# Six seven-product blocks behind groups 39 to 54 of the down projections' second half, in place of five behind 40 to 52

## The chip, the cores and the metric

One core of one Trainium2 chip runs the whole program. The metric is the device time of one execution in microseconds (us), the median of several executions. Float32 matrices are multiplied on TensorE (PE); VectorE (DVE), ScalarE (ACT) and GpSimd (POOL) prepare operands and finish results, and SyncE (SP) issues most of the DMAs.

## The reference

Two layers. Each takes the residual stream x (256 tokens, 2048 features) through a token mixer with its projections and a layer norm, and then through a gated FFN with a causal convolution over three tokens, again with a layer norm:

```python
def conv_ffn(x, w_gate, w_up, conv_w, conv_b, w_down):
    g = x @ w_gate
    u = x @ w_up
    ...
    return (jax.nn.silu(gc) * u) @ w_down

y = conv_ffn(x, w_gate[l], w_up[l], conv_w[l], conv_b[l], w_down[l])
x = layer_norm(ALPHA * x + y, ln2_g[l], ln2_b[l])
```

What is changed lies in the last product, the hidden matrix h (256 x 5632) times w_down (5632 x 2048), once per layer.

## The kernel before

Every weight and every activation is split into a high and a low part (`whi`, `wlo`; the two parts of `hT`), and a product is three matmuls: high by high, high by low, low by high. ACT makes a high part by a copy (L721, function `split_hi`), DVE the low part by a subtraction (L1011, `split_lo`).

**Groups and the ring.** The down projection is cut into groups: 256 rows of w_down by 512 of its columns, 512 KB, one DMA from SP (L498) into a slot of the ring `raw`. The ring has six slots, so the load of group n waits until PE has used group n - 6. A group is 12 matmuls of 128 x 512: two token tiles, two row tiles, three matmuls each (`rows_times_chunk`, L1557 to L1559). The four column chunks are taken one after the other; each half of the projection is two chunks. There are 22 row pairs.

**Seven-product blocks.** For some row pairs the two groups of a half (chunk 2 and chunk 3, say) aren't computed as groups. A block takes the pair's 256 rows and the 1024 columns of the half, and forms the 2 by 2 block product from seven products in place of eight: 21 matmuls (L1738 to L1740, `set_of_products`) in place of 24. Its weights come by two more DMAs of 512 KB (`sraw`, L550), which SP issues once PE has made the second and the fourth product of the block before. DVE adds up factors (L1213, L1217, L1219), ACT makes high parts (`shi`, L806), DVE low parts (`slo`, L1228). There is one buffer for all blocks. Sums over the left operand are made once per layer for six pairs (`forms`) and used by both halves. The table `SETS_AT` says behind which group a block runs: six blocks in the first half, five in the second, three groups apart there. With five the second half has 34 groups and the projection 66 (0 to 65).

**What follows the last block.** Three groups later by its own program, DVE folds the products into the residual stream, one part behind each low split: `y_chunk` (L1076), then `add_products` parts 0, 1 and 2 (L1094/L1095; L1097/L1098 with the statistics L1112; L1100/L1101), and frees PSUM banks 4 to 7. POOL waits for the end of the last block and then loads the second layer norm's gain and bias, each spread over all partitions (`lnb2` over `mix`, L696 and L697, 1 MB each). In the last layer ACT copies these in six pieces into PSUM (`gain_or_bias`, L778), from group `GB_AT` on, `GB_STEP` pieces behind each high split; the first waits for the banks that DVE frees after part 2.

**The end of a projection.** The last five groups (`SKEW`, function `skewed_end`) are taken tile by tile: first the six matmuls of each for token tile 0, then those of tile 1, the last two of these cut in halves of 256 columns (L1612 to L1615), so that the layer norm of tile 0 can begin early. Before each of the five, in the pass over tile 0, PE waits for that group's low part (`lo_done`).

```python
if n in SET_AFTER:
    set_of_products(layer, SET_AFTER.index(n))
...
summed = SETS_AT[half][-1] + 3
if n == summed:
    y_chunk(layer, 1, 2 * half, in_banks(2 * half))
```

Of the kernel before, what the change touches and what calls it, by code (L numbers as in the profile page):

```python
# [46 lines left out]
OUT_ENDS = [OUT_STARTS[c] + OUT_LENGTHS[c] for c in range(NC_OUT)]  # L47
BASE_FFN = OUT_ENDS[-1]
BASE_DOWN = BASE_FFN + 2 * NC_FF * GC
SETS_AT = ((8, 12, 16, 20, 24, 28), (40, 43, 46, 49, 52))  # L50
SETS = [(half, i) for half in range(2) for i in range(len(SETS_AT[half]))]
SET_AFTER = [SETS_AT[half][i] for half, i in SETS]
SET_LOAD = [-1] + SET_AFTER[:-1]
HALF_GROUPS = [2 * (GD - len(a)) for a in SETS_AT]
DOWN = sum(HALF_GROUPS)
DOWN_ENDS = [HALF_GROUPS[0] // 2, HALF_GROUPS[0], HALF_GROUPS[0] + HALF_GROUPS[1] // 2, DOWN]
PREPARED = len(SETS_AT[0])
FORM_STEP = [a - 1 for a in SET_AFTER]
# [13 lines left out]
def down_group(n):  # L72

    c = next(c for c in range(NC_OUT) if n < DOWN_ENDS[c])
    first = (0, *DOWN_ENDS)[c]
    return c, n - first, n - first + len(SETS_AT[c // 2])

# [174 lines left out]

PAIRS = 2 * NC_FF
POOL_PIECE = NC_OUT - 1
GB_AT, GB_STEP = 60, 1
GAIN_BANKS, BIAS_BANKS = (4, 5, 6), (7, 0, 1)
ROWS_AT = 128
MASKS = 16 * 3
# [2 lines left out]
def program(nc, x, x_t, w_in, lb_t, a_norm_w, c_sinks, w_out, ln1_g, ln1_b, w_gate, w_up, par_t,  # L261
# [4 lines left out]
    with ctx:  # L266
# [183 lines left out]
        def third_form(pair):  # L450

            if pair < len(SETS_AT[1]):
                return hT[:, GK * pair, :, P:SEQ]
# [1535 lines left out]
```

## Time and profile before

| | |
|---|---|
| median of 3 runs | 2206.3 us (2206.0 to 2206.33) |
| the profiled execution | 2205.56 us |
| its span, first to last instruction | 2203.6 us |
| PE busy | 2189.4 us, 99% |
| DVE busy | 1582.8 us, 72% |
| ACT busy | 1077.7 us, 49% |
| DMA, mean | 191 GB/s |
| granted TensorE clock, mean | 0.999 |

The profiled execution lies 0.74 us under the median, and 1.96 us of it lie outside the span. A busy PE is not a PE at its peak: a matmul's row is as long as its way through the array, and the next begins before it ends. So the time is in the distances between starts. Layer 0's down projection runs from 866 us, layer 1's from 1962 us.

### The profile page before, as it was taken

What the parts mean: (1) busy time and instruction counts of PE and PEld (TensorE: products, weight loads), DVE (VectorE), ACT (ScalarE), POOL (GpSimd) and SP (SyncE); (2) the same over time, 40 slices, a digit from 0 to 9 for tenths busy, and PEclk for the clock granted to TensorE, in tenths of its full rate; (3) what the DMA queues carried; (4) which work ended last, traced back from release to release, by engine and by line L of the source; (5) the groups of instructions that cost most, each with busy time, mean ns of one, the idle gap of its engine ahead of it and who ended that gap; (6) DMA issues with size and microseconds to landing.
All of it is one profiled execution on the core that took longest, in us unless ns stands there. A gap on an engine that the chain in (4) does not pass through costs nothing.

```text
span 2203.6 us, 28552 instructions
## 1 busy us (share of the span) xinstructions
PE 2189.4 (99%) x11340; PEld 1876.3 (85%) x11340; DVE 1582.8 (72%) x2020; ACT 1077.7 (49%) x1353; POOL 249.4 (11%) x250
## 2 busy tenths in 40 slices
PE   9999999999999999999999999999999999999998
PEld 7888888888888888888888888888888888888886
DVE  6656688776666666887785566897866676668877
ACT  5444565444444444544454455554444444445444
POOL 1751010220000000000008410102200000000001
PEclk9999999999999999999999999999999999999999
DMA  8655565666666666666665554756666666666665
GB/s 278 198 163 162 154 238 161 184 188 188 189 190 191 191 191 211 201 201 200 214 192 169 166 161 148 246 161 185 190 191 189 188 188 191 190 211 205 197 207 174
DMA packets 207654, 420.95 MB, mean 191 GB/s; under 512 B 13056, under 2 KB 15136, under 8 KB 206496
## 3 DMA queue, kind: packets, MB, share of 16 engines
q1 hardware_dynamic: 204656, 406.37, 60.0%
q0 software_dynamic: 2432, 12.22, 1.5%
q8 instruction: 90, 1.47, 0.3%
q10 hardware_dynamic: 432, 0.52, 0.1%
q14 instruction: 44, 0.36, 0.0%
HBM read 416.97 MB, written 2.10 MB: 190 GB/s over the span
## 4 chain that ended last, share of the span: by engine, by line
PE 98%; DVE 1%; DMA 0%; ACT 0%; issue 0%; POOLq 0%; POOL 0%; SPq 0%; DVEq 0%
PE ps L1671 29%; PE ps L1675 15%; PE ps L1559 14%; PE ps L1557 14%; PE ps L1558 14%; PE ps L1738 2%; PE ps L1740 2%; PE ps L1739 2%; PE ps L1602 1%; PE ps L1845 1%; PE ps L1819 1%; PE ps L1796 1%; PE ps L1717 0%; PE ps L1716 0%; PE ps L1718 0%; DMA raw<-in_w_in_dram 0%
## 5 line engine op out<-in xcount | busy, mean ns | idle before, releaser
L1011 DVE TENSOR_TENSOR wlo<-raw,whi 128x1024 fp32r<-128x1024 f32 x711 | 894.9, 1271 | 441.5 <-ACT whi L721 436.0
L721 ACT ACTIVATE whi<-raw 128x1024 fp32r<-128x1024 f32 x711 | 740.9, 1057 | 625.0 <-DMA raw<-in_w_up_dram 219.5
L1671 PE MATMUL ps<-xT,whi 128*128 128x512 f32 x2816 | 657.3, 390 | 0.0
L1671 PEld LDWEIGHTS ps<-xT,whi 128*128 128x128 f32 x2816 | 522.4, 188 | 104.5 <-ACT qkT L742 0.4
L1675 PEld LDWEIGHTS ps<-xT,wlo 128*128 128x128 f32 x2816 | 350.5, 192 | 7.5
L1675 PE MATMUL ps<-xT,wlo 128*128 128x256 f32 x2816 | 352.8, 283 | 0.0
L1557 PE MATMUL ps<-whi,xT 128*128 128x512 f32 x872 | 350.1, 402 | 0.0
L1559 PE MATMUL ps<-whi,xT 128*128 128x512 f32 x872 | 340.4, 390 | 0.0
L1558 PE MATMUL ps<-wlo,xT 128*128 128x512 f32 x872 | 339.6, 389 | 0.0
L1557 PE MATMUL ps<-whi,hT 128*128 128x512 f32 x520 | 202.3, 389 | 0.0
L1558 PE MATMUL ps<-wlo,hT 128*128 128x512 f32 x520 | 202.3, 389 | 0.0
L1559 PE MATMUL ps<-whi,hT 128*128 128x512 f32 x520 | 202.3, 389 | 0.0
L1559 PEld LDWEIGHTS ps<-whi,xT 128*128 128x128 f32 x872 | 163.6, 188 | 35.2
L1558 PEld LDWEIGHTS ps<-wlo,xT 128*128 128x128 f32 x872 | 164.0, 188 | 32.0
L1557 PEld LDWEIGHTS ps<-whi,xT 128*128 128x128 f32 x872 | 163.9, 188 | 31.9 <-issue 0.2
L429 POOL TENSOR_TENSOR spare<-spare 128x1 f32<-128x1 f32 x6 | 6.2, 1033 | 1202.7 <-PE ps L1740 1149.1
L806 ACT ACTIVATE shi<-sraw 128x1024 fp32r<-128x1024 f32 (+1 forms) x66 | 78.5, 1203 | 104.0 <-DMA sraw<-in_w_down_dram 64.0
L1558 PEld LDWEIGHTS ps<-wlo,hT 128*128 128x128 f32 x520 | 97.6, 188 | 20.4
L1559 PEld LDWEIGHTS ps<-whi,hT 128*128 128x128 f32 x520 | 97.6, 188 | 20.2
L1557 PEld LDWEIGHTS ps<-whi,hT 128*128 128x128 f32 x520 | 97.6, 188 | 20.1
L590 POOL TENSOR_TENSOR xres<-xres,lnb 128x512 f32<-128x512 f32 x32 | 53.9, 1685 | 314.5 <-PE ps L1675 261.1
L1228 DVE TENSOR_TENSOR slo<-sraw,shi 128x1024 fp32r<-128x1024 f32 (+1 forms) x66 | 88.7, 1398 | 0.7
(273 smaller groups left out, 1809.4 us busy)
## 6 DMA issues: line engine op xcount, KB each, us to landing
raw<-in_w_gate_dram SPq DMA_DIRECT2D x176, 512.0 KB, 4.0
raw<-in_w_up_dram SPq DMA_DIRECT2D x176, 512.0 KB, 3.9
raw<-in_w_in_dram SPq DMA_DIRECT2D x175, 512.0 KB, 3.7
raw<-in_w_down_dram SPq DMA_DIRECT2D x132, 512.0 KB, 3.7
raw<-in_w_out_dram SPq DMA_DIRECT2D x52, 512.0 KB, 3.7
sraw<-in_w_down_dram SPq DMA_DIRECT2D x44, 512.0 KB, 5.5
oraw<-in_w_out_dram SPq DMA_DIRECT2D x12, 512.0 KB, 5.0
xres<-in_x_dram POOLq DMA_DIRECT2D x4, 512.0 KB, 5.1
```

What stands on the lines that cost most here:

```text
L590: ins = pool.tensor_tensor(xres[:, t, cols], xres[:, t, cols], lnb1[:, a, cols], (ALU.mult, ALU.add)[a])
L721: act.activation(whi[:, s, :, :], raw[:, s, :, :], ACT.Copy).then_inc(hi_done, 1)
L806: act.activation(shi[:, slots, :], sraw[:, slots, :], ACT.Copy).then_inc(set_hi, 1)
L1011: dve.tensor_tensor(wlo[:, s, :, :], raw[:, s, :, :], whi[:, s, :, :].bitcast(F32), ALU.subtract)\
L1228: dve.tensor_tensor(slo[:, slots, :], sraw[:, slots, :], shi[:, slots, :].bitcast(F32), ALU.subtract).then_inc(set_lo, 1)
L1557: pe.matmul(ps[:, bank, :], hi, whi[:, s, kk, :], start=start and kk == 0, stop=False)
L1558: pe.matmul(ps[:, bank, :], hi, wlo[:, s, kk, :], start=False, stop=False)
L1559: ins = pe.matmul(ps[:, bank, :], lo, whi[:, s, kk, :], start=False, stop=stop and kk == GK - 1)
L1671: return pe.matmul(ps[:, bank, :], whi[:, s, kk, m * P:(m + 1) * P], xT[:, kt, :, :].rearrange("p a s -> p (a s)"), start=kt == 0, stop=kt ...
L1675: return pe.matmul(ps[:, bank, 0:SEQ], wlo[:, s, kk, m * P:(m + 1) * P], xT[:, kt, 0, :], start=False, stop=False, skip_group_check=True)
L1738: pe.matmul(ps[:, bank, :], hi, shi[:, s, :], start=fresh, stop=False)
L1739: pe.matmul(ps[:, bank, :], hi, slo[:, s, :], start=False, stop=False)
```

## The change

The table gets a sixth block in the second half and begins it one group earlier; the distance of three groups stays. The second half then has 32 groups, the projection 64 (0 to 63), and the last block stands behind group 54. The copies of gain and bias begin at group 61, two pieces behind each split.

```diff
-SETS_AT = ((8, 12, 16, 20, 24, 28), (40, 43, 46, 49, 52))
+SETS_AT = ((8, 12, 16, 20, 24, 28), (39, 42, 45, 48, 51, 54))
-GB_AT, GB_STEP = 60, 1
+GB_AT, GB_STEP = 61, 2
```

DVE at the end of layer 1's down projection, before (the low splits of groups 53 to 65 among the parts of the summing; `x6` is six in a row):

```order
L1011 TENSOR_TENSOR wlo<-raw,whi 128x1024 [waits hi_done] x3
L1076 SCALAR_TENSOR_TENSOR xres<-xres,ps 128x512 [waits set_used,pe_used]
...
L1100 TENSOR_TENSOR xres<-xres,ps 128x512
L1101 TENSOR_TENSOR xres<-xres,ps 128x2x512 [waits dve_link]
L1011 TENSOR_TENSOR wlo<-raw,whi 128x1024 [waits dve_link,hi_done]
L1011 TENSOR_TENSOR wlo<-raw,whi 128x1024 [waits hi_done] x6
L1275 TENSOR_TENSOR xres<-xres,ps 128x512 [waits first_tile]
```

And now (the splits are those of groups 55 to 63):

```order
L1011 TENSOR_TENSOR wlo<-raw,whi 128x1024 [waits hi_done] x3
L1076 SCALAR_TENSOR_TENSOR xres<-xres,ps 128x512 [waits set_used,pe_used]
...
L1100 TENSOR_TENSOR xres<-xres,ps 128x512
L1101 TENSOR_TENSOR xres<-xres,ps 128x2x512 [waits dve_link]
L1011 TENSOR_TENSOR wlo<-raw,whi 128x1024 [waits dve_link,hi_done]
L1011 TENSOR_TENSOR wlo<-raw,whi 128x1024 [waits hi_done] x2
L1275 TENSOR_TENSOR xres<-xres,ps 128x512 [waits first_tile]
```

The summing keeps its place behind the last block, but three splits are left behind it in place of seven, and they are groups 61, 62 and 63, the last three of the tile-by-tile end.

ACT at the same place, before (from the high split of group 60; L778 are the copies into PSUM):

```order
L721 ACTIVATE whi<-raw 128x1024 [waits pe_used,raw_in4]
L778 ACTIVATE ps<-mix 128x512 [waits psum_free4,h_full,ln2_in]
L721 ACTIVATE whi<-raw 128x1024 [waits pe_used,raw_in5]
L778 ACTIVATE ps<-mix 128x512 [waits psum_free5]
L721 ACTIVATE whi<-raw 128x1024 [waits pe_used,raw_in0]
L778 ACTIVATE ps<-mix 128x512 [waits psum_free6]
```

And now (from the split of group 61):

```order
L721 ACTIVATE whi<-raw 128x1024 [waits pe_used,raw_in3]
L778 ACTIVATE ps<-mix 128x512 [waits psum_free4,h_full,ln2_in]
L778 ACTIVATE ps<-mix 128x512 [waits psum_free5]
L721 ACTIVATE whi<-raw 128x1024 [waits pe_used,raw_in4]
L778 ACTIVATE ps<-mix 128x512 [waits psum_free6]
L778 ACTIVATE ps<-mix 128x512 [waits psum_free7]
```

Two copies now stand ahead of each of the splits of groups 62 and 63, and the first waits for the bank that DVE frees behind L1101.

## Rows read from the trace of the kernel before

**Rows 1.** The page: busy time by engine, and the chain that ended last

```profile
PE 2189.4 (99%) x11340; PEld 1876.3 (85%) x11340; DVE 1582.8 (72%) x2020; ACT 1077.7 (49%) x1353; POOL 249.4 (11%) x250
...
PE 98%; DVE 1%; DMA 0%; ACT 0%; issue 0%; POOLq 0%; POOL 0%; SPq 0%; DVEq 0%
```

**Rows 2.** Waits of PE's weight loads, 1962 to 2204 us (total, times, longest)

```profile
PEld ps L1738 <- DVE slo L1228: 0.3, 1, 0.3
```

**Rows 3.** Timeline of PE, layer 1: start us, us, engine, line, operation

```profile
2102.33 0.39 PE L1738 MATMUL ps<-shi,hT 128*128 128x512 f32 x1
...
2107.09 0.39 PE L1557 MATMUL ps<-whi,hT 128*128 128x512 f32 x1
...
2115.25 0.39 PE L1738 MATMUL ps<-shi,hT 128*128 128x512 f32 x1
...
2141.09 0.39 PE L1738 MATMUL ps<-shi,hT 128*128 128x512 f32 x1
...
2158.96 0.39 PE L1557 MATMUL ps<-whi,hT 128*128 128x512 f32 x1
```

**Rows 4.** Layer 0: PE's first group behind the last block; DVE; ACT

```profile
1062.76 0.39 PE L1557 MATMUL ps<-whi,hT 128*128 128x512 f32 x1
...
1076.73 5.83 DVE L1011 TENSOR_TENSOR wlo<-raw,whi 128x1024 fp32r<-128x1024 f32 x5 [0.43 <-DVE xres L1101]
...
1073.76 1.06 ACT L721 ACTIVATE whi<-raw 128x1024 fp32r<-128x1024 f32 x1 [10.82 <-DMA raw<-in_w_down_dram]
```

**Rows 5.** Timeline of DVE, layer 1, last block to norm; bracketed: idle before, releaser

```profile
2149.76 1.23 DVE L1213 TENSOR_TENSOR sraw<-sraw 128x1024 f32<-128x1024 f32 x1 [3.17 <-DMA sraw<-in_w_down_dram]
...
2152.47 4.03 DVE L1228 TENSOR_TENSOR slo<-sraw,shi 128x1024 fp32r<-128x1024 f32 x3
...
2159.83 1.27 DVE L1076 SCALAR_TENSOR_TENSOR xres<-xres,ps 128x512 f32<-128x512 f32 x2
...
2169.50 1.22 DVE L1011 TENSOR_TENSOR wlo<-raw,whi 128x1024 fp32r<-128x1024 f32 x1
...
2171.36 1.22 DVE L1101 TENSOR_TENSOR xres<-xres,ps 128x1024 f32<-128x1024 f32 x1
2173.01 4.76 DVE L1011 TENSOR_TENSOR wlo<-raw,whi 128x1024 fp32r<-128x1024 f32 x4 [0.43 <-DVE xres L1101]
```

**Rows 6.** Timeline of ACT, layer 1, over the same stretch

```profile
2153.44 5.79 ACT L721 ACTIVATE whi<-raw 128x1024 fp32r<-128x1024 f32 x6
2171.22 1.06 ACT L721 ACTIVATE whi<-raw 128x1024 fp32r<-128x1024 f32 x1 [12.00 <-DMA raw<-in_w_down_dram]
...
2173.47 0.58 ACT L778 ACTIVATE ps<-mix 128x512 f32<-128x512 f32 x1
2173.99 1.04 ACT L721 ACTIVATE whi<-raw 128x1024 fp32r<-128x1024 f32 x1
2174.94 0.58 ACT L778 ACTIVATE ps<-mix 128x512 f32<-128x512 f32 x1
```

**Rows 7.** POOL's and SP's issues; then DMA load by stretch (share, GB/s last)

```profile
2159.91 0.59 POOL L696 DMA_DIRECT2D mix<-in_ln_g_dram  x1
...
2161.87 0.37 SPq L498 DMA_DIRECT2D raw<-in_w_down_dram  x1
...
1030.00:1045.00 15.00, 15.00 (x68) 12.43 (x67) 11.84 (x11) 8.15 (x9) 0.00 (x0) 1.00 0.62 199
...
2166.00:2173.00 7.00, 7.00 (x32) 5.81 (x31) 6.44 (x7) 1.56 (x2) 0.00 (x0) 1.00 0.96 334
```

**Rows 8.** The page: DMA issues of the ring's loads (KB each, median us to landing)

```profile
raw<-in_w_down_dram SPq DMA_DIRECT2D x132, 512.0 KB, 3.7
```

**Rows 9.** Layer 0, the shortest passage: PE's block begins, DVE's next L1213

```profile
1019.18 0.39 PE L1738 MATMUL ps<-shi,hT 128*128 128x512 f32 x1
...
1027.24 1.23 DVE L1213 TENSOR_TENSOR sraw<-sraw 128x1024 f32<-128x1024 f32 x1 [2.31 <-DMA sraw<-in_w_down_dram]
```

**Rows 10.** The turn of the layers: busy and share of each engine, granted clock

```profile
1096.00:1106.00 10.00, 9.29 (x67) 8.10 (x66) 8.03 (x19) 7.12 (x13) 3.24 (x6) 1.00 0.81 278
```

## The prediction

> **What bounds the kernel now.** I read the page first: PE is busy 99% of the span and makes up 98% of the chain that ended last [rows 1]. So a matmul saved is time saved, as long as PE never waits. Then the waits of PE: in the whole of layer 1's down projection there is one, 0.3 us, in the middle of the fifth block of the second half [rows 2]. Then the timeline of PE for what a matmul costs. The row says 0.39 us, but that is its length; from the first group behind a block to the next block are 36 matmuls, 2107.09 to 2115.25, so one costs 0.2267 us and a group of 12 costs 2.72; the 21 of a block, 2102.33 to 2107.09, cost 4.76 at the same pace [rows 3].
>
> The third thing to see is how thin the cover is at the end of the projection. Call E the moment at which PE begins the first group behind the last block: 2158.96 in layer 1 and 1062.76 in layer 0 [rows 3, 4]. DVE goes from the block's low parts through three splits straight into the summing at E + 0.87, and its last piece, L1101, ends at 2172.58, E + 13.62. Only then comes the next low split, at E + 14.05, done at E + 15.27 [rows 5]. Before the change this is group 59. ACT's high splits show a second delay: six groups in a row at 2153.44 (53 to 58), then 12.00 us of waiting for the load of 59, which is used from 2171.22, E + 12.26 [rows 6]. That load was issued at 2161.87, right behind the 2 MB of gain and bias from 2159.91, and the DMA engines were 0.96 busy at 334 GB/s from 2166 to 2173, where a stretch between blocks shows 0.62 and 199 [rows 7]. It took 9.3 us, to E + 12.2, where the median is 3.7 [rows 6, 7, 8]. PE wants group 59 at E + 6 x 2.72 = E + 16.32, so today the margin is 1.05 us. In layer 0 it is much the same: the low split begins at 1076.73, E + 13.97, and, as five of them take 5.83 us, 1.15 us apart, the first is done at about E + 15.2 [rows 4].
>
> **The change part by part.** *Saved.* Per layer two groups go and one block comes: 24 matmuls less, 21 more. Three by 0.2267 us by two layers is **1.36 us less**. The Trainium skill, "TensorE: Matmul & The Clock Gate", section "Back-to-back issue gap", states about 131 ns per matmul of 512 columns in a sustained stream; by that figure six matmuls would be worth 0.79 us, and the sum below 3.9 us in place of 3.3. The trace has 0.2267 us for the very instructions, so the measured pace is used.
>
> *Added, and hidden.* DMA bytes don't change: two loads of the ring go, two of `sraw` come, all 512 KB. ACT and DVE lose two splits and gain a block's work, some 5 us of DVE per layer. In the steady stretch that is covered: with blocks three groups apart the period is 12.92 us [rows 3]; DVE's work in it runs from the start of L1213 at 2149.76 to the end of its third split at 2159.83, 10.1 us [rows 5]. The first block moves one group earlier, into a stretch where DVE and the loads are done well before PE; I cost that at nothing. What the period can't take is a late load: SP issues the second `sraw` load 12 x 0.2267 = 2.72 us after a block begins, and DVE needs 2152.47 - 2149.76 = 2.7 us and, at a pace of 1000 columns in 1.15 us, the 2.9 us of the first two of the three low parts until it has what PE wants 1.36 us into the block [rows 5]: 4.3 us before PE's start. So the load may take 12.92 - 2.72 - 4.3 = 5.9 us. From issue to DVE's start the eight cases of the trace took 5.34 us (block at 1019.18, DVE at 1027.24) to 5.95 us (2141.09 and 2149.76), and the longest is the one with PE's 0.3 us [rows 2, 3, 5, 9]. There are five such passages per layer now, not four: 0 to 0.3 us more each, and I take 0.
>
> *Added, and not hidden.* The last block moves two groups on in the numbering, from 52 to 54, but the projection ends at 63, not at 65. The tile-by-tile end began eight groups behind E, at E + 21.76; now it begins four groups behind E. DVE's order is the same (three splits, the summing with three splits in it), so the split done at about E + 15.2 is that of group 61. PE reaches it much sooner: groups 55 to 58 take 4 x 2.72 = 10.88, and 59 and 60 six matmuls each, 1.36: **PE wants group 61 at E + 13.60**. The low part of 60, E + 2169.50 - 2158.96 + 1.22 = E + 11.76, is in time for E + 12.24.
>
> Layer 0: 61 is ready at E + 15.20, a wait of 1.60 us. 62 is ready at E + 16.35 and 63 at E + 17.50, and PE, at 1.36 us a group, wants them at 16.56 and 17.92. **1.60 us lost.**
>
> Layer 1: 61 is ready at E + 15.27. But ACT now copies gain and bias between the splits. After the high split of 61, at E + 13.3, the first copy waits for the banks that DVE frees between L1101 and its next split, until about E + 14.05. Copies start 0.52 us apart from what follows them and a split 0.95 [rows 6]: two copies, 14.05 and 14.57, the high split of 62 from 15.09 to 16.15, its low part at about 17.4; two copies, the high split of 63 from 17.08 to 18.14, its low part at 19.4. PE: 61 from 15.27 to 16.63, 62 from 17.4 to 18.76, 63 from 19.4 to 20.76. Without waits it would be through at E + 4 x 2.72 + 5 x 1.36 = E + 17.68. **3.08 us lost.** In both layers the norm behind follows the first token tile and only shifts; DVE's and ACT's rows before it have gaps.
>
> The sum is 1.60 + 3.08 - 1.36 = **3.3 us slower**. Against the profiled execution, 2205.56 us, that is 2208.9; the median of the runs shown lies 0.74 higher, so I forecast **2209.6 us**, 0.15% more. A measurement of this kernel tells about 0.2%, 4.4 us, from no change: under 2201.9 is faster, over 2210.7 slower, so this counts as the same.
>
> **Bounds of the lost time.** It can't be under 0. The two ends of the summing's start come from the load's time: at 5.34 us rather than the 5.70 and 5.95 of the two last blocks, DVE would be 0.4 to 0.6 us earlier in each layer, which makes 3.8 us lost, not 4.7, a net of +2.4. At the other end, in layer 1 ACT's high split of 61 has only 0.3 us to spare against DVE, so a load that lands a microsecond later costs 0.7 there and about 0.3 in layer 0 where it lands earlier today: +4.3.
>
> **The rivals.**
>
> *The cover holds* (chance 0.14 with partial forms of it). PE waits in neither tail, or hardly: 2204.9 to 2207.9 us. For it speaks that PE waited nowhere in these tails before; against it the margin of 1.05 us, where the change takes 2.7 us away.
>
> *Slower by over 0.2%: the loads behind the gain and bias come later than DVE* (0.17). Place: `raw` for groups 61 to 63. The price is one for one from the point at which the high split of 61 starts after E + 12.6 (DVE's last sum less the split); today's starts are E + 12.26 in layer 1 and 1073.76, E + 11.0, in layer 0 [rows 4, 6]. The lost time has to grow from 4.68 to 5.77 us to cross the bound; with loads 1.5 us later it grows by 1.2 and 0.8, to 2211.6 us. For it: 0.96 of the DMA engines in use. Against: the same bytes are in flight as before.
>
> *The blocks starve* (0.05). A load of 6.3 us rather than 5.6 at each of ten passages costs 0.4 us each: 2213.6 us. One of eight passages crossed the limit, and by little.
>
> *The clock falls in the waits* (0.02). At the turn of the layers PE stops for 0.71 us in all of 1096 to 1106 and the granted clock stays 1.00, the level of 2.4 GHz [rows 10]; no row shows a stop of 1.6 us. At 1.2 GHz the seven microseconds of tile 1 would take up to 14 in one layer: 2216.6 us. The Trainium skill, "TensorE: Matmul & The Clock Gate", says in "HAM oscillation" that idle gaps of PE can put it back to half rate; the rows shown decide nothing on gaps of this size.
>
> **How the numbers follow.** The forecast, waits in both tails with 3.0 to 5.7 us lost, has 0.62: 2207.9 to 2210.6, likeliest 2209.6. Range: the low end takes in half of the first rival, 2206.0; the high end goes to 2212.0, past the second rival's figure, and leaves out starved blocks and a fallen clock. Slower by over 0.2%: 0.17 + 0.05 + 0.02, less what of the second rival stays under the bound, 0.22. Faster by over 0.2% would need more than three times the matmuls saved: 0.01. Same: 0.77.
>
> **What would show it.** PE: 6 matmuls less; first matmul of the third group of the tile-by-tile end preceded by some 1.6 us in both layers, the waits put down to `wlo` (L1011); in layer 1 two more, about 0.8 and 0.6 us. DVE's L1101 ends near E + 13.6. ACT's first copy waits for DVE. If PE waits in layer 1 only once, the copies weren't the cause of the rest and 1.5 us of my sum are wrong; if the tails show no waits, the step that PE overtakes DVE is wrong; if waits stand within the blocks, the passage is what I mis-sized.

## The result, and the profile after

The changed kernel takes 2210.12 us in the median of 22 runs (2208.56 to 2211.06), the kernel before 2206.13 us in 22 runs (2205.08 to 2207.55). The ratio is 1.0018, with a 95% interval of 1.0012 to 1.0024: 4.0 us slower, where 3.3 were forecast. The profiled executions are 2209.4 and 2205.56 us, 3.84 us apart, and what follows is the account of these 3.84 us.

The first rows are from the page of the changed kernel's profile: busy time and instructions; the chain that ended last; and two rows of the costliest groups, where the last column is the idle time ahead of the instructions and what ended it:

```profile
PE 2189.6 (99%) x11334; PEld 1874.6 (85%) x11334; DVE 1590.7 (72%) x2028; ACT 1080.5 (49%) x1355; POOL 245.6 (11%) x250
...
PE 96%; DVE 3%; DMA 1%; issue 0%; ACT 0%; POOLq 0%; POOL 0%; DVEq 0%; PEld 0%; ACTq 0%
...
L1557 PE MATMUL ps<-whi,hT 128*128 128x512 f32 x504 | 196.5, 390 | 3.0 <-DVE wlo L1011 3.0
...
L1557 PEld LDWEIGHTS ps<-whi,hT 128*128 128x128 f32 x504 | 94.6, 188 | 24.3 <-DVE wlo L1011 4.8
```

Six matmuls are gone (11334 for 11340), and PE is still busy 99%. But PE's share of the chain is 96%, for 98% in [rows 1], the rest having gone to DVE and DMA, and matmuls of the down projection's groups now wait for DVE's low splits: 4.8 us by the weight loads, which come first after a wait, 3.0 us by the matmuls. The kernel before had no such wait. The busy share of PE doesn't show it, since 4 us are 0.2% of the span.

Where do the waits stand? The waits of the weight loads in layer 1's down projection (total, times, longest), which answer to the single row of [rows 2]:

```profile
PEld ps L1557 <- DVE wlo L1011: 2.9, 3, 1.4
PEld ps L1738 <- DVE slo L1228: 0.6, 2, 0.3
```

The same in layer 0:

```profile
PEld ps L1557 <- DVE wlo L1011: 1.9, 1, 1.9
PEld ps L1738 <- DVE slo L1228: 0.7, 2, 0.4
```

One wait for a low split in layer 0 and three in layer 1, as forecast. The timeline of PE in layer 1, from the first group behind the last block (E is now 2171.20) to the tile-by-tile end:

```profile
2171.20 0.39 PE L1557 MATMUL ps<-whi,hT 128*128 128x512 f32 x1
...
2184.57 0.39 PE L1559 MATMUL ps<-whi,hT 128*128 128x512 f32 x1
2185.98 0.50 PE L1557 MATMUL ps<-whi,hT 128*128 128x512 f32 x1 [1.02 <-DVE wlo L1011]
2186.32 0.40 PE L1558 MATMUL ps<-wlo,hT 128*128 128x512 f32 x1
...
2187.85 0.50 PE L1557 MATMUL ps<-whi,hT 128*128 128x512 f32 x1 [0.22 <-DVE wlo L1011]
...
2189.84 0.50 PE L1557 MATMUL ps<-whi,hT 128*128 128x512 f32 x1 [0.33 <-DVE wlo L1011]
...
2195.40 0.28 PE L1612 MATMUL ps<-whi,hT 128*128 128x256 f32 x1
```

The three rows with a bracket are the first matmuls of groups 61, 62 and 63. The bracket counts idle time from the modelled end of the last matmul, so it understates the loss; distances between starts give it whole. Without waits the halved matmuls (L1612) begin 4 x 2.72 + 5 x 1.36 + 3 x 1.36 = 21.76 us behind E. Here they begin at E + 24.20, 2.44 us late. Each restart also has its own small price: the first matmul has 0.50 us for 0.39, and the next starts 0.34 behind it, not 0.23. In layer 0 there is one wait. DVE's splits from that of 61 on, PE's first matmul of 61, and the first of the halved matmuls:

```profile
1087.68 4.63 DVE L1011 TENSOR_TENSOR wlo<-raw,whi 128x1024 fp32r<-128x1024 f32 x4 [0.43 <-DVE xres L1101]
...
1088.96 0.50 PE L1557 MATMUL ps<-whi,hT 128*128 128x512 f32 x1 [1.48 <-DVE wlo L1011]
...
1097.27 0.28 PE L1612 MATMUL ps<-whi,hT 128*128 128x256 f32 x1
```

E is 1073.72 there, so the halved matmuls begin at E + 23.55, 1.79 us late.

DVE in the same tail of layer 1, answering to [rows 5]:

```profile
2168.11 3.49 DVE L1011 TENSOR_TENSOR wlo<-raw,whi 128x1024 fp32r<-128x1024 f32 x3
2171.52 1.28 DVE L1076 SCALAR_TENSOR_TENSOR xres<-xres,ps 128x512 f32<-128x512 f32 x2
...
2183.05 1.22 DVE L1101 TENSOR_TENSOR xres<-xres,ps 128x1024 f32<-128x1024 f32 x1
2184.70 1.23 DVE L1011 TENSOR_TENSOR wlo<-raw,whi 128x1024 fp32r<-128x1024 f32 x1 [0.43 <-DVE xres L1101]
2186.57 1.22 DVE L1011 TENSOR_TENSOR wlo<-raw,whi 128x1024 fp32r<-128x1024 f32 x1 [0.65 <-ACT whi L721]
2188.56 1.22 DVE L1011 TENSOR_TENSOR wlo<-raw,whi 128x1024 fp32r<-128x1024 f32 x1 [0.76 <-ACT whi L721]
```

And ACT, answering to [rows 6]:

```profile
2181.43 1.06 ACT L721 ACTIVATE whi<-raw 128x1024 fp32r<-128x1024 f32 x1 [9.64 <-DMA raw<-in_w_down_dram]
2184.44 1.12 ACT L778 ACTIVATE ps<-mix 128x512 f32<-128x512 f32 x2 [1.95 <-DVEq L1106]
2185.50 1.04 ACT L721 ACTIVATE whi<-raw 128x1024 fp32r<-128x1024 f32 x1
2186.45 1.10 ACT L778 ACTIVATE ps<-mix 128x512 f32<-128x512 f32 x2
2187.49 1.04 ACT L721 ACTIVATE whi<-raw 128x1024 fp32r<-128x1024 f32 x1
```

The low split of 61 starts right behind the summing, at 2184.70, and PE's first matmul of 61 stands 0.05 us behind its end. The splits of 62 and 63 each wait for ACT (0.65 and 0.76 us), which had the high part of 61 long before, stood 1.95 us until DVE freed the banks, and then put two copies ahead of each split. So the account of the profiled executions is:

| | us |
|---|---|
| six matmuls less | -1.36 |
| tail of layer 0 | +1.79 |
| tail of layer 1 | +2.44 |
| waits inside blocks, 0.78 in place of 0.25 | +0.53 |
| ahead of the first block of layer 0, where nothing was changed | +0.40 |
| sum | 3.80 of 3.84 |

The waits inside blocks are counted by starts too: how much longer than 4.76 us the 21 matmuls of a block take, with the step into them. They scatter from one trace to the next (see the section on the prediction), so their +0.53 is that of this pair and not a settled price.

### The profile page after: what moved, and what is told of

Read it like the earlier page. It is cut to its first block, busy times and chain, and to the rows that moved or that the text cites. A ratio compares the mean times of both kernels' runs of the same rounds, so it can differ in the third digit from the quotient of the medians.

```text
span 2207.4 us, 28552 instructions
## 1 busy us (share of the span) xinstructions
PE 2189.6 (99%) x11334; PEld 1874.6 (85%) x11334; DVE 1590.7 (72%) x2028; ACT 1080.5 (49%) x1355; POOL 245.6 (11%) x250
## 4 chain that ended last, share of the span: by engine, by line
PE 96%; DVE 3%; DMA 1%; issue 0%; ACT 0%; POOLq 0%; POOL 0%; DVEq 0%; PEld 0%; ACTq 0%
PE ps L1671 29%; PE ps L1675 15%; PE ps L1557 13%; PE ps L1559 13%; PE ps L1558 13%; PE ps L1738 2%; PE ps L1739 2%; PE ps L1740 2%; PE ps L1602 1%; PE ps L1845 1%; DVE wlo L1011 1%; PE ps L1819 1%; PE ps L1796 1%; DMA sraw<-in_w_down_dram 0%; PE ps L1717 0%; PE ps L1718 0%
## 5 line engine op out<-in xcount | busy, mean ns | idle before, releaser
L1557 PE MATMUL ps<-whi,hT 128*128 128x512 f32 x504 | 196.5, 390 | 3.0 <-DVE wlo L1011 3.0
L1559 PE MATMUL ps<-whi,hT 128*128 128x512 f32 x504 | 196.1, 389 | 0.0
L1558 PE MATMUL ps<-wlo,hT 128*128 128x512 f32 x504 | 196.1, 389 | 0.0
L806 ACT ACTIVATE shi<-sraw 128x1024 fp32r<-128x1024 f32 (+1 forms) x72 | 85.5, 1203 | 117.9 <-DMA sraw<-in_w_down_dram 71.1
L1557 PEld LDWEIGHTS ps<-whi,hT 128*128 128x128 f32 x504 | 94.6, 188 | 24.3 <-DVE wlo L1011 4.8
L1559 PEld LDWEIGHTS ps<-whi,hT 128*128 128x128 f32 x504 | 94.6, 188 | 19.8
L1228 DVE TENSOR_TENSOR slo<-sraw,shi 128x1024 fp32r<-128x1024 f32 (+1 forms) x72 | 96.7, 1398 | 0.8
```

The lines of the kernel that those rows point to most:

```text
L806: act.activation(shi[:, slots, :], sraw[:, slots, :], ACT.Copy).then_inc(set_hi, 1)
L1228: dve.tensor_tensor(slo[:, slots, :], sraw[:, slots, :], shi[:, slots, :].bitcast(F32), ALU.subtract).then_inc(set_lo, 1)
L1557: pe.matmul(ps[:, bank, :], hi, whi[:, s, kk, :], start=start and kk == 0, stop=False)
L1558: pe.matmul(ps[:, bank, :], hi, wlo[:, s, kk, :], start=False, stop=False)
L1559: ins = pe.matmul(ps[:, bank, :], lo, whi[:, s, kk, :], start=False, stop=stop and kk == GK - 1)
```

## The experiments

Each kernel was timed in 11 runs beside the kernel before, which gave 2205.7 to 2206.2 us. The intervals of these ratios are about 0.0009 to either side, some 2 us, so the waits in the traces, counted as above, carry the finer verdicts. A trace is one execution of each kernel.

**e1_last52: six blocks, but two groups more between the last of them and the end.** Against the changed kernel:

```diff
-SETS_AT = (..., (39, 42, 45, 48, 51, 54))
+SETS_AT = (..., (37, 40, 43, 46, 49, 52))
```

> Six blocks as in the change, but all two groups earlier, behind 37 to 52, so that the tile-by-tile end begins six groups behind the last block and not four. Theory (the distance from the last block to the end costs the time): PE wants the low part that follows the summing at E + 16.3 and has it at about E + 15.2, so the waits in both tails vanish (1.8 and 2.4 us in the changed kernel's trace) and the six saved matmuls of 1.36 us stand: about 2205.3 us, 0.3 to 1 us under the kernel before, with 0.2 to 0.8 us of waits inside the blocks. Rival (the sixth block's own work on DVE, ACT and DMA costs the time): no better than 2208.

Measured: 2204.86 us (2204.03 to 2205.78), ratio 0.9992 (0.9983 to 1.0001). In both layers the halved matmuls begin at E + 27.2, exactly six groups and eight half groups: no wait in either tail. Timeline of DVE there in layer 1, where E is 2163.67:

```profile
2175.53 1.22 DVE L1101 TENSOR_TENSOR xres<-xres,ps 128x1024 f32<-128x1024 f32 x1
2177.18 4.63 DVE L1011 TENSOR_TENSOR wlo<-raw,whi 128x1024 fp32r<-128x1024 f32 x4 [0.43 <-DVE xres L1101]
```

The split behind the summing starts at E + 13.5, no earlier than in the changed kernel. But it is now the one of group 59, wanted at E + 16.3. So six blocks as such don't cost the 4 us; the distance of the last from the end does. The waits inside blocks are 0.71 us here for 0.25 before. The medians are 1.38 us apart, in the direction forecast, though the interval doesn't exclude no change. The profiled executions are only 0.70 apart: 1.36 less for the matmuls, 0.46 more inside blocks, and 0.19 more ahead of the first block. So the time agrees with the saving, but doesn't show the whole of it.

**e2_five_late: no sixth block, but the last one as near the end as in the change.**

```diff
-SETS_AT = (..., (39, 42, 45, 48, 51, 54))
-GB_AT, GB_STEP = 61, 2
+SETS_AT = (..., (44, 47, 50, 53, 56))
+GB_AT, GB_STEP = 63, 2
```

> Five blocks as before the change, but behind 44 to 56 of 66 groups, so that four groups lie between the last block and the tile-by-tile end, as in the changed kernel; copies from group 63 on, two at a time. No sixth block, so no matmul is saved. Theory: the tails wait as in the change, 1.8 us in layer 0 and 2.4 to 3.1 in layer 1: about 2210.3 us, 4.2 over the kernel before. Rival (the sixth block costs the time): 2206.1, as before.

Measured: 2210.66 us (2210.14 to 2211.22), ratio 1.0018 (1.0009 to 1.0027). The tails lose 1.91 us in layer 0 and 2.97 in layer 1 (halved matmuls at E + 23.67 and E + 24.73). With five blocks the waits inside them are 0.99 us. So the tails lose as much as in the change, and more, without a sixth block: with e1 the two halves of the change are told apart.

**e3_copies_last: all copies of gain and bias behind the last split.**

```diff
-GB_AT, GB_STEP = 61, 2
+GB_AT, GB_STEP = 63, 6
```

> The changed kernel with all six copies of gain and bias behind the high split of the last group, 63, so that none stands ahead of a split. Theory: layer 1 waits once, for the low part of 61, 1.2 to 1.6 us, and no more for 62 and 63; layer 0 stays at 1.8; about 2209.3 us, 0.8 under the changed kernel. The copies end near E + 19.3, before the norm of tile 0 needs them. Rival (the copies do not matter): 2210.1 with three waits in layer 1. Second rival (the copies now delay the norm): over 2210.5.

Measured: 2209.02 us (2207.51 to 2210.25), ratio 1.0011 (1.0002 to 1.002). Layer 1 waits for a low split once and loses 1.46 us in its tail (E + 23.22), as much as layer 0 (1.48, E + 23.24). ACT in layer 1, where E is 2170.49:

```profile
2183.20 1.06 ACT L721 ACTIVATE whi<-raw 128x1024 fp32r<-128x1024 f32 x1 [0.25 <-DMA raw<-in_w_down_dram]
2184.16 3.18 ACT L778 ACTIVATE ps<-mix 128x512 f32<-128x512 f32 x6
...
2191.58 0.29 ACT L754 ACTIVATE lns<-mv,eps 128x1 f32<-128x1 f32 x1 [2.73 <-DVE mv L1293]
```

The six copies are done at 2187.3 and ACT then waits 2.73 us for DVE's statistics, so they cost nothing here. The second and third wait of layer 1 are the copies'; the first, common to both layers, is not.

**e4_ln2_late: the loads of gain and bias out of the way, in layer 0.** POOL, ahead of the two loads:

```diff
+if layer == 0:
+    wait_groups(pool, layer, BASE_DOWN + 59)
 carry_wait(pool, 3)
```

> The changed kernel, but in layer 0 the loads of gain and bias wait until PE has done group 58, some 11 us later, so that the ring's loads of groups 61 to 63 no longer run beside 2 MB. Theory (DVE's summing decides, not the loads): the load of 61 lands in about 4 us, ACT makes its high part 4 us sooner, and PE's wait in layer 0 stays at 1.6 to 1.9 us; the time stays at 2210.1. Rival (the loads behind gain and bias decide): the wait in layer 0 goes, 2208.3.

Measured: 2210.51 us (2209.89 to 2211.61), ratio 1.0018 (1.0009 to 1.0027). The first of the ring's loads behind the block (that of 61) now lands in 3.9 us, not 7.5 as in the changed kernel. The timeline of ACT and of DVE in layer 0, where E is 1075.52 (the kernel's lines are two further on):

```profile
1082.32 1.06 ACT L723 ACTIVATE whi<-raw 128x1024 fp32r<-128x1024 f32 x1 [6.53 <-DMA raw<-in_w_down_dram]
...
1087.92 1.22 DVE L1103 TENSOR_TENSOR xres<-xres,ps 128x1024 f32<-128x1024 f32 x1
1089.57 3.50 DVE L1013 TENSOR_TENSOR wlo<-raw,whi 128x1024 fp32r<-128x1024 f32 x3 [0.43 <-DVE xres L1103]
```

ACT has the high part of 61 at E + 7.9, six microseconds before DVE turns to it, and PE waits as before: its weight loads show one wait of 2.0 us for the low split in layer 0, and by starts the tail loses 1.89 us. The late loads, which the waits of ACT make so visible (10 to 12 us), cost nothing: ACT would have stood there anyway.

**e5_last53: the step between.**

```diff
-SETS_AT = (..., (39, 42, 45, 48, 51, 54))
+SETS_AT = (..., (38, 41, 44, 47, 50, 53))
```

> The step between the change and e1_last52: six blocks behind 38 to 53, five groups between the last block and the tile-by-tile end. Theory: the low part behind the summing is now that of group 60, wanted at E + 13.6 + 1.36 = E + 14.96 and ready at E + 14.7 to 15.3: 0 to 0.3 us of waiting in layer 0; in layer 1 the copies ahead of the split of 63 add 0.5 to 1.2 us. Sum about 1.3 us over e1_last52: 2206.2, between the two (2205.4 to 2207.2). Rival (each group of distance is worth the same, 1 us per layer and group): 2207.5.

Measured: 2204.96 us (2203.63 to 2205.24), ratio 0.9994 (0.9985 to 1.0003). The tails lose 0.22 us in layer 0 and 0.39 in layer 1 (E + 24.70 and E + 24.87 for 24.48). The loss isn't in proportion to the distance: nothing at 52, 0.6 us at 53, 4.2 at 54. The time is 1.2 us under what I expected, and below the range I gave. The 0.5 to 1.2 us for the copies didn't come: with one more group of 2.72 us ahead, only the split of 63 still waited for ACT, 0.37 us, and PE wanted it later. And the blocks lost nothing in this trace (0.03 us), where e1 lost 0.71, which hides the 0.61 us of the tails: the two spans are equal.

**e6_sum_late: in layer 0, the last part of the summing behind the last split.**

```diff
-                    if n == summed + 3:
+                    if n == (DOWN - 1 if layer == 0 and half == 1 else summed + 3):
                         add_products(layer, 1, 2 * half, 2)
                         free_products()
```

> The changed kernel, but in layer 0 the last part of the summing (part 2, 1.9 us) and the freeing of its banks come behind the low split of the last group, 63, and not ahead of that of 61. Theory (DVE's order delays 61): the split of 61 then starts when ACT has its high part, E + 11.5, and is done at E + 12.8, before PE wants it at E + 13.6; the wait in layer 0 goes whole, 1.8 us, layer 1 keeps its 2.4: 2208.3 us. Rival (the part only moves its delay to the norm behind it, since DVE has it to do in any case): 2210.

Measured: 2208.04 us (2206.8 to 2209.41), ratio 1.0008 (0.9999 to 1.0017). DVE in layer 0, where E is 1073.71:

```profile
1083.86 1.22 DVE L1011 TENSOR_TENSOR wlo<-raw,whi 128x1024 fp32r<-128x1024 f32 x1
1085.33 3.88 DVE L1011 TENSOR_TENSOR wlo<-raw,whi 128x1024 fp32r<-128x1024 f32 x3 [0.24 <-ACT whi L721]
1089.12 0.68 DVE L1100 TENSOR_TENSOR xres<-xres,ps 128x512 f32<-128x512 f32 x1
1089.84 1.22 DVE L1101 TENSOR_TENSOR xres<-xres,ps 128x1024 f32<-128x1024 f32 x1
```

The split of 61 starts at E + 11.6, and the halved matmuls at E + 21.76: the tail of layer 0 loses nothing. Layer 1, left as it was, loses 2.75. The same work in another order, and the wait is gone. Nor does the part move its delay to the norm, as the rival had it: DVE begins the norm at 1092.63, where it did so at 1093.39 in the changed kernel, and from the halved matmuls of layer 0 to the first block of layer 1 it is 891.3 us in both.

**e7_sraw_first: do a block's loads get through sooner ahead of the ring's?** Against e1_last52, SP's order within a step:

```diff
-                    load(w_down, layer, 0, BASE_DOWN + n, pair * GK, c * CW)
                     if n - RING in SET_LOAD:
...
+                    load(w_down, layer, 0, BASE_DOWN + n, pair * GK, c * CW)
```

> e1_last52 with SP's order changed: the two loads of a block's weights are issued ahead of the ring's load of the same step, not behind it. Theory (the waits inside blocks come from the time of those loads, which share the DMA engines with the ring's load): from the second load's issue to DVE's start 4.5 to 5.2 us in place of 5.3 to 6, no waits inside blocks, 2204.4 us, 0.2 to 0.8 under e1_last52. Rival (the length is the loads' own): the same as e1_last52, 2204.9, with waits of 0.1 to 0.4 us inside blocks.

Measured: 2204.85 us (2204.17 to 2206.14), ratio 0.9993 (0.9985 to 1.0002), the same as e1_last52. The page's row of these loads, first of e1_last52:

```profile
sraw<-in_w_down_dram SPq DMA_DIRECT2D x48, 512.0 KB, 5.7
```

and of e7_sraw_first:

```profile
sraw<-in_w_down_dram SPq DMA_DIRECT2D x48, 512.0 KB, 4.6
```

In the median a load is 1.1 us shorter. But from the second load's issue to DVE's start the ten passages take 4.4 to 6.05 us, where e1_last52 has 5.3 to 6.01: the middle moves and the worst case doesn't, and only the worst case makes PE wait. Layer 1 shows no wait inside blocks, layer 0 two. That sharing with the ring's load of the same step makes the waits is not borne out, neither by the time nor by the longest passages; what makes the long cases stays open. They have a favourite place: in layer 0, in six of the seven traces with six blocks (all but e5), the largest wait inside blocks is in the second block of the half, 0.25 to 1.7 us. No run tests why.

**e8_four_apart: the kernel before, its five blocks further apart.** Against the kernel before:

```diff
-SETS_AT = (..., (40, 43, 46, 49, 52))
+SETS_AT = (..., (36, 40, 44, 48, 52))
```

> The kernel before with its five blocks of the second half four groups apart, behind 36, 40, 44, 48 and 52, the last where it was. Theory (blocks three apart leave a load 5.9 us, and the loads take 5.3 to 6): the period is 15.6 us, the load may take 8.6, PE waits nowhere inside these blocks, where the kernel before shows 0.2 and 0.3 us, and DVE is through with the last block's low parts earlier; 2205.9 us, too little under 2206.2 to be told by the time, so the trace's waits decide. Rival (the waits inside blocks are PE's or the semaphores' own): the same 0.1 to 0.3 us per layer remain.

Measured: 2207.81 us (2207.34 to 2208.27) beside 2205.72 for the kernel before, ratio 1.0009 (1.0 to 1.0018): 2.1 us slower, which I hadn't expected; the interval just touches no change. Waits of the weight loads in layer 0 (layer 1 has the same):

```profile
PEld ps L1738 <- DVE slo L1228: 0.8, 1, 0.8
PEld ps L1738 <- issue: 0.5, 1, 0.5
```

And PE at the first block of the half in layer 0:

```profile
995.30 0.39 PE L1559 MATMUL ps<-whi,hT 128*128 128x512 f32 x1
996.04 0.50 PE L1738 MATMUL ps<-shi,hT 128*128 128x512 f32 x1 [0.35 <-DVE slo L1228]
...
997.80 0.47 PE L1738 MATMUL ps<-shi,hT 128*128 128x512 f32 x1
```

Both waits are in the first block, behind group 36, 1.03 us per layer by starts, so the two layers account for the 2.1 us. DVE comes to that block straight from the first half's summing (the block's L1213 starts at 992.05 without a pause), so it is too early there, much as 54 is too late: in both places the summing stands ahead of what PE wants. That the summing is the cause here is read from this order; no run moves it. The four blocks behind the first show no wait in either layer. So the part of the expectation on blocks four apart held, and the time went to a place that the kernel before doesn't use.

## Why the prediction was right

- *What bounds the kernel, and the saving.* Right. PE's starts are 0.2267 us apart here as before, and the account closes with six matmuls at that pace. e1_last52, which has six blocks and no wait in the tails, is 1.38 us under the kernel before in the medians and 0.70 in the profiled pair, where more waits inside blocks take the rest; the first is so near 1.36 by luck.
- *PE wants 61 at E + 13.60, DVE's split is done at about E + 15.2.* Right. In layer 0 the split was done at E + 15.2 and the tail lost 1.79 us, of which I had 1.60; the rest is the price of the restart, some 0.1 us, and the 0.06 us from the split's end to the first matmul, which I hadn't counted. That it is DVE's order is shown by e6 (the order alone removes it), and that it isn't the ring's loads by e4.
- *Layer 1, 3.08 us.* The mechanism was right, the size was 0.64 too high in the profiled run: 2.44 us. Two terms of the sum were mis-sized, each by about half of that. The first is the start of the summing. I took it from the last block of the kernel before, whose load had taken 5.95 us; this time the last block's load took 5.4 us and DVE began at E + 0.32, not E + 0.87, and so ended L1101 at E + 13.07. I had that as a bound (0.4 to 0.6 us earlier) and it went to that end. e2_five_late shows the other end, 2.97. The second is the copies. Their two waits were forecast at about 0.8 and 0.6 us; in starts they are 0.37 and 0.49, each with 0.11 of restart. I had let the first copy begin 0.43 us behind the end of L1101, together with DVE's next split; it began 0.17 behind it (2184.27 and 2184.44 in the rows above), and so ACT's split of 62 began at E + 14.30, not E + 15.09. e3 removes these two waits and leaves the first.
- *The passages between blocks, which I took at 0.* Wrong by half a microsecond. The waits inside blocks are 0.78 us in the changed kernel for 0.25 before. I had the limit, 5.9 us, and saw that the longest of eight passages lay on it; with ten such passages now in place of eight, zero was the low end and not the middle. How much of the 0.53 us the change makes isn't shown, since the waits scatter: with six blocks both layers together lose from nothing (e5) to 2.5 us (e4, which has the changed kernel's blocks; 2.0 of them in layer 0), and e2 loses 0.99 with five. A term like this moves a single profile by more than the saving.
- *The rivals.* The cover did not hold. The loads behind the gain and bias were not the cause: e4 shows it for layer 0, and in both layers of the changed kernel ACT's split of 61 began at E + 10.2 to 10.5, two microseconds ahead of the limit of E + 12.6. That rival was also priced too high: with loads 1.5 us later, layer 0 stands at E + 11.0 + 1.5 = E + 12.5, inside the limit, and would have lost nothing where I had 0.8; for the same reason the 0.3 us in the upper bound is too much. The blocks lost 0.78 us, not the 0.4 at each of ten passages of the rival that has them starve. The clock did not fall: the row below is the stretch with the waits of layer 1 (busy and count of each engine, then granted clock, DMA share and GB/s), and the granted clock stays 1.00, the level of 2.4 GHz.

```profile
2184.00:2192.00 8.00, 6.43 (x26) 4.36 (x25) 4.43 (x5) 6.58 (x10) 0.00 (x0) 1.00 0.00 0
```

- *The sum.* 3.3 forecast, 3.84 in the profiled pair and 4.0 in the medians. The blocks (0.53) and layer 0's tail (0.19) made it too low, layer 1's tail (0.64) too high. That these nearly cancel is luck, and what is left of the pair's difference is mostly the 0.40 us that lie ahead of anything that was changed.

## What to carry to other kernels

When work is moved towards the end of a stage, don't ask only whether the engine that follows it has time on average, but which of its later items the consumer will ask for first, and when: here PE takes the last five groups at half price per item in its first pass, and moving the last block made two of the six groups ahead of the wanted one half-priced, which took 2.7 us off a margin of 1.05. While such a margin lasts a shift costs nothing, and past it every further step is paid in full (0, 0.6 and 4.2 us of waits in the tails for three positions one group apart), so try the neighbouring positions before giving up an idea: the same six blocks one or two groups earlier measured 2204.9 to 2205.0 us, with 0.6 to 0.7 us of waits in all. Whether that is faster than the kernel before, at 2206.2, the intervals leave open. And the most visible wait of a helper engine (12 us of ACT for a DMA) need not be the one that counts; see what the engine behind it is doing at that moment.

## What the runs showed of the hardware that was not expected

- After a wait, the first matmul of 512 columns has 0.50 us for 0.39, and the next one starts 0.34 us behind it, where the pace is 0.2267: about 0.11 us for each restart, on top of the wait. The three waits of layer 1 so cost 0.3 us more than their sum.
- Putting a block's two loads of 512 KB ahead of the ring's load in SP's order took their median from 5.7 to 4.6 us, and left the longest passages at 6 us (e7).
- With 2 MB of POOL's loads started some 2 us ahead, the first of the ring's loads behind them took 7.3 to 9.3 us in the two layers of the kernel before and of the changed one; with POOL's loads held back, 3.9 (e4).
